# A streaming encoder layer on eight cores: the bias fetch moves behind the first row scales, weights are cast into an idle buffer, and ten of the last tile's weight units are loaded a phase sooner

## The chip, the cores and the metric

The kernel runs on all eight cores of one Trainium2 chip, with the batch divided among them and no traffic between cores. The metric is the device time of the slowest core in microseconds. Before the change it is 3283.24 us, the median of three runs (3282.46 to 3296.72 us).

## The reference, cut to what matters

One layer with two groups of sequences that share the weights. Each core has 4 prompt sequences of 2048 rows and 4 sample sequences of 16 rows.

```python
xn = rms_norm(x, norm_mix)
u, g, q, k, v = split(xn @ w_in)                # D_MODEL 1024 -> 2560 columns
uc = causal_conv(u); h = rg_lru(uc)             # width 512, gates, a scan over time
y_lru = gelu(g) * h
y_att = attend(q, k, v)                         # chunk band of 576 keys, learned bias table
x = x + concat(rms_norm(y_lru), rms_norm(y_att)) @ w_out
xn = rms_norm(x, norm_ffn)
x = x + (silu(xn @ w_gate) * (xn @ w_up)) @ w_down   # D_FF = 2816
y = rms_norm(x, norm_final)
```

The sample group attends 512 cached rows besides its own 16 and starts from a stored state. Weights arrive as float32; the matmuls use bfloat16.

## The kernel before, in words

**Tiles and phases.** A core has 17 tiles: 16 of 512 prompt rows (tiles 0 to 15) and one of 64 sample rows (tile 16). In phase `p` the mixing half (projections, recurrence, attention, output projection) of tile `p` runs beside the feed-forward half of tile `p-1`. Phase 0 is mixing alone, phase 16 is tile 15's feed-forward beside the sample tile's mixing, phase 17 is the sample tile's feed-forward alone, and what is left of the last norm is in phase 18. A phase has 66 slots (`NSLOTS`). `plan_of` gives the mixing steps of each slot: the squares of the first norm at slots 10 to 13, projections from slot 18, the first attention round at slot 34, the output projection `o` from slot 43. Feed-forward takes one chunk a slot: 44 gate and up chunks in turn ("gu", 8 matmuls each), then two halves of 11 down chunks. Every engine walks through the same phases and slots in its own program and waits on semaphores; the order on each engine is the order in which its code is written.

**Weights.** Feed-forward weights come in units of 512 KB in bfloat16 (a gate or up unit serves two chunks): 34 a phase, through a ring of `NFW` = 5 places in `fw`. The list `f_loads` holds them in order, and a unit may be loaded when the unit five places earlier has been used. Mixing weights go through a like ring of 5 in `mw`. In the first use they are cast from float32 on their way in, by a DMA that POOL issues (`cast_mixing` for the first 14 mixing units, `cast_direct` for the first 34 feed-forward units, 1 MB of float32 each). SP writes each cast unit back to the scratch tensor `wsc` in bfloat16 (`keep`, `mkeep`; semaphores `s_kept`, `s_mkept`), and all later phases load it from there, by DMAs of SP (`fw<-wsc`). Casts 5 to 33 wait also for the keep of the unit whose place they take. SP's list `order` is sorted by the slot in which each transfer is due.

**POOL.** Its program holds the set-up memsets, the bias fetch (`bias_tables`: the bias table goes by SP to `ext` in DRAM and comes back in Toeplitz form, behind a wait on `s_ext`), the reciprocal roots of all norms (`rsqrt`), parts of the recurrence, the casts, and the stores of `y`. The first `rsqrt` of tile 0 stands behind the bias fetch and the memsets. In phases 17 and 18 only `rsqrt` and stores are left on it.

**Buffers the change touches.** `hT` (22 rows of 512 bfloat16 per partition) holds the feed-forward product, written by VectorE at L1034 and first used in phase 1. `tmp` (through the view `ahead`), `upre`, `X[:, parity]` (cached keys and values pass through it in phase 16) and `ya` have their last use for the sample tile's mixing in phase 16.

PE's lines: L612 turns normed rows, L663 and L675 project, L684 gates, L713 and L741 attention, L782 output projection, L629 gate and up, L645 down. `f_loaded` is PE's wait for a feed-forward unit.

Of the kernel before, what the change touches and what calls it, by code (L numbers as in the profile page):

```python
# [7 lines left out]
BF16 = mybir.dt.bfloat16  # L8
# [24 lines left out]
NMIX = 14  # L33
NDIR = 34
# [116 lines left out]
def build(NSEQ, SEQ, NS, DSEQ=16):  # L151
# [79 lines left out]
    xload_at = {}  # L231
    for p in range(J + 2):
        for s in range(NSLOTS):
# [5 lines left out]
            if 1 <= p <= J:  # L239
                j, ck = p - 1, chunk(p - 1, s)  # L240
                if ck[0] in "gu":
                    take_f((ck[0], j, ck[1]), s % 4)
                    if ck[1] % 2 == 0:
                        f_loads.append([(j, ck[0], ck[1] // 2), (ck[0], j, ck[1] + 1), now + 2])
                else:
                    if ck[2] == 0:
                        for b in range(tiles[j]["nb"]):
                            take_f(("d", j, ck[1], b), b)
                    if ck[2] % 2 == 0:
                        i = ck[2] // 2  # L250
                        f_loads.append([(j, "dn", ck[1], i), 10 * j + 5 * ck[1] + i + 1 if i < 5 else
                                        ("d", j, ck[1], tiles[j]["nb"] - 1), now + (1 if i < 5 else 0)])
# [32 lines left out]
    direct_at = {(0, 40 + i): i for i in range(NFW)}  # L285
    direct_at |= {divmod(f_loads[i - NFW][2] - 1, NSLOTS): i for i in range(NFW, NDIR)}
# [12 lines left out]
    with ExitStack() as es:  # L299
# [200 lines left out]
        s_kept = [sem("kept%d" % i) for i in range(NFW)]  # L500
        s_m = [sem("m%d" % i) for i in range(NMW)]
# [17 lines left out]

        uv = lambda T, c: upre[:, c, 0:T["nseg"] * (3 + T["L"])].rearrange("p (s l) -> p s l", s=T["nseg"])  # L520
# [6 lines left out]
        xnew = lambda p, b: ahead[0:tiles[p]["nr"], b, :] if p >= 2 else X[0:tiles[p]["nr"], p, b, :]  # L527
        yv = lambda c: gbuf[:, c, :].bitcast(BF16)[:, 0:512]
# [51 lines left out]
        def _(pe):  # L580
# [12 lines left out]
            def f_loaded(*blk):  # L593
                i = fslot[blk]
                if i < NDIR:
                    pe.wait_ge(s_fc[i % NFW], 16 * (i // NFW + 1))
# [19 lines left out]
            def feed_forward(j, s):  # L616
                T = tiles[j]
                nb, nr, TS, ck = T["nb"], T["nr"], slice(0, T["ntok"]), chunk(j, s)
                if ck[0] in "gu":
# [4 lines left out]
                    if f % 2 == 0:  # L624
                        f_loaded(j, ck[0], f // 2)
                    wv = fw[:, fslot[j, ck[0], f // 2] % NFW, :].rearrange("p (k a c) -> p a k c", k=8, a=2)
# [393 lines left out]
        def _(v):  # L1020
            setup_vector(v)

            def feed_forward(j, s):
                T, ck, TS = tiles[j], chunk(j, s), slice(0, tiles[j]["ntok"])
                nb, nr = T["nb"], T["nr"]
                if ck[0] == "u":
# [6 lines left out]
                    wait_ffilled(v, ("u", j, f))  # L1033
                    v.scalar_tensor_tensor(out=hT[:, f, TS], in0=s0, scalar=0.5, in1=psF[tu][:, TS], op0=ALU.mult,  # L1034
# [188 lines left out]
        def _(g):  # L1223
# [127 lines left out]
            def cast_direct(i):  # L1351

                (_, *key), _, _ = f_loads[i]
                if i >= NFW:
# [5 lines left out]
                    g.wait_ge(s_kept[i % NFW], 16 * (i // NFW))  # L1360
                w = original(key)
                k, c = w.shape[1:]
                g.dma_start(out=fw[:, i % NFW, 0:k * c].rearrange("p (k c) -> p k c", k=k), in_=w).then_inc(s_fc[i % NFW], 16)
# [6 lines left out]

            for p in range(J + 2):
                for s in range(NSLOTS):
                    if (p, s) == (0, 33):
# [12 lines left out]
                    if p >= 2 and 1 <= s <= tiles[p - 2]["nb"]:  # L1386
                        store(p - 2, s - 1)
# [37 lines left out]
        def _(sp):  # L1425
            setup_sync(sp)

            for what, *x in order:
                if what == "f":
# [6 lines left out]
                    if x[0] - NFW < NDIR:  # L1436
                        sp.wait_ge(s_kept[x[0] % NFW], 16 * (x[0] // NFW))
                    w = scratch((kind, *at))
                    if j == 1:
                        kept = fslot[0, kind, *at]  # L1440
                        sp.wait_ge(s_kept[kept % NFW], 16 * (kept // NFW + 1))
                    sp.dma_start(out=fw[:, x[0] % NFW, 0:w.shape[1]], in_=w).then_inc(s_f[x[0] % NFW], 16)
                elif what == "keep":
                    (_, *key), _, _ = f_loads[x[0]]
                    w = scratch(key)
                    sp.wait_ge(s_fc[x[0] % NFW], 16 * (x[0] // NFW + 1))
                    sp.dma_start(out=w, in_=fw[:, x[0] % NFW, 0:w.shape[1]]).then_inc(s_kept[x[0] % NFW], 16)
# [87 lines left out]
```

## Time and profile before

| | us |
|---|---|
| median of three runs | 3283.24 |
| the profiled execution, its own time | 3273.79 |
| its span, core 1, the slowest | 3272.2 |
| span of the eight cores | 3251.9 to 3272.2 |
| TensorE busy in the span | 3091.7 (94%) |
| VectorE, ScalarE, POOL busy | 1613.2, 1463.0, 854.8 |
| bytes moved, mean rate | 569.45 MB, 174 GB/s |

The profile has one execution, of the slowest core. A group's busy time says how long an engine worked; the idle time in brackets behind a row, with its releaser, says what it waited for just before. Since TensorE is busy for 94% of the span, the places where it is not are few: the start, before its first feed-forward chunk; phase 1, in which every unit is cast; and the last 80 us.

### The profile page before, as it was taken

The page shows a single profiled execution, that of the slowest core. Times are in us where ns is not written, and L with a number is a line of the kernel's source. Part 1 is how long each engine was busy: PE and PEld are TensorE (multiplying, and loading weights), DVE is VectorE, ACT ScalarE, POOL GpSimd, SP SyncE. Part 2 cuts the span into 40 slices and gives each one's busy share as a digit, 9 for nine tenths or more (in the row PEclk, how much of TensorE's full clock was granted, in tenths as well). Part 3 has the DMA queues.
Part 4 walks back from the last instruction along what each step waited for, and adds up shares of the span by engine and source line. Part 5 has one row for each costly group of instructions (what it writes and reads, how often), then busy time and mean ns, then how long its engine had stood idle before and what let it go on. Part 6 is the DMA issues. An engine that isn't in the chain of part 4 may idle for free.

```text
span 3272.2 us, 58728 instructions; the slowest of 8 cores (3251.9 to 3272.2 us)
## 1 busy us (share of the span) xinstructions
PE 3091.7 (94%) x18298; PEld 1527.1 (47%) x18298; DVE 1613.2 (49%) x2422; ACT 1463.0 (45%) x2671; POOL 854.8 (26%) x1466
## 2 busy tenths in 40 slices
PE   4699899999999999999999999999999999999984
PEld 1345345454444545454444545444454545445442
DVE  4454454545555454555546464554646455553432
ACT  3345263452626354362626345272625526263331
POOL 4233131322313122231312122141223223132131
PEclk9899999999999999999999999999999999999996
DMA  9899966757555554755565464665556465554957
GB/s 165 173 192 209 202 163 158 203 135 199 161 171 162 166 182 113 220 167 171 162 182 173 124 212 132 188 177 166 182 150 198 126 201 154 171 177 119 274 157 222
DMA packets 198153, 569.45 MB, mean 174 GB/s; under 512 B 21528, under 2 KB 61024, under 8 KB 197856
## 3 DMA queue, kind: packets, MB, share of 16 engines
q1 hardware_dynamic: 124928, 436.84, 46.9%
q0 software_dynamic: 71616, 128.03, 16.2%
q8 instruction: 162, 2.65, 0.3%
q14 instruction: 135, 1.11, 0.1%
q10 hardware_dynamic: 1312, 0.81, 0.1%
HBM read 524.65 MB, written 68.24 MB: 181 GB/s over the span
## 4 chain that ended last, share of the span: by engine, by line
PE 85%; DMA 7%; issue 2%; POOL 2%; ACT 1%; DVE 1%; SPq 1%; ACTq 0%; DVEq 0%; POOLq 0%
PE psF L629 34%; PE psF L645 17%; PE psM L663 13%; PE psM L782 7%; PE psM L675 4%; DMA fw<-wsc 3%; PE psM L713 3%; PE psO L741 2%; PE psM L612 2%; PE psM L717 2%; DMA fw<-w_up 1%; PE psM L684 1%; PE psM L766 0%; DMA fw<-w_down 0%; DMA fw<-w_gate 0%
## 5 line engine op out<-in xcount | busy, mean ns | idle before, releaser
L629 PE MATMUL psF<-ffnT,fw 128*128 128x512 bf16 (+1 forms) x5984 | 1320.9, 372 | 53.6 <-DMA fw<-wsc 38.3
L629 PEld LDWEIGHTS psF<-ffnT,fw 128*128 128x128 bf16 x5984 | 562.5, 99 | 683.8 <-issue 72.4
L645 PE MATMUL psF<-fw,hT 128*128 128x512 bf16 (+1 forms) x2860 | 665.4, 381 | 8.7 <-DVE X L1042 4.7
L663 PE MATMUL psM<-actT,mw 128*128 128x512 bf16 (+1 forms) x2176 | 494.0, 371 | 5.0 <-ACT gbuf L859 3.3
L645 PEld LDWEIGHTS psF<-fw,hT 128*128 128x128 bf16 (+1 forms) x2860 | 271.7, 98 | 333.6 <-issue 46.0
L825 ACT ACTIVATE scr<-psF 128x512 f32<-128x512 f32 (+1 forms) x374 | 214.0, 572 | 459.7 <-PE psF L629 457.7
L1034 DVE SCALAR_TENSOR_TENSOR hT<-scr,psF 128x512 bf16<-128x512 f32 (+1 forms) x374 | 246.9, 660 | 254.9 <-PE psF L629 221.6
L1030 DVE SCALAR_TENSOR_TENSOR scr<-scr,psF 128x512 f32<-128x512 f32 (+1 forms) x374 | 244.8, 655 | 227.3 <-ACT scr L825 227.0
L944 ACT ACTIVATE pT<-psM 128x512 bf16<-128x512 f32 x464 | 252.2, 595 | 186.5 <-PE psM L717 175.3
L663 PEld LDWEIGHTS psM<-actT,mw 128*128 128x128 bf16 x2176 | 207.3, 98 | 255.2 <-issue 14.3
L1229 POOL TENSOR_SCALAR st<-st 128x1 f32<-128x1 f32 (+1 forms) x195 | 52.0, 267 | 1019.6 <-ACT xsb L977 538.6
L977 ACT ACTIVATE xsb<-X 128x1024 bf16<-128x1024 f32 (+1 forms) x65 | 68.7, 1057 | 363.9 <-DVE X L1165 363.9
L1165 DVE SCALAR_TENSOR_TENSOR X<-psM,st,X 128x512 f32<-128x512 f32 (+1 forms) x130 | 97.6, 751 | 257.3 <-PE psM L782 257.2
L713 PE MATMUL psM<-qT,kT 128*128 128x256 bf16 (+1 forms) x1188 | 188.1, 267 | 12.5 <-ACT upre L881 6.1
L1079 DVE SCALAR_TENSOR_TENSOR tmp<-upre,cst,tmp 128x512 f32<-128x512 f32 (+1 forms) x204 | 155.4, 762 | 22.7 <-DVE tmp L1075 0.5
L833 ACT ACTIVATE xsb<-X 128x1024 bf16<-128x1024 f32 (+1 forms) x65 | 68.1, 1050 | 204.3 <-DVE X L1042 204.3
L675 PE MATMUL psM<-mw,actT 128*128 128x512 bf16 (+1 forms) x656 | 155.0, 379 | 0.8 <-DMA mw<-wsc 0.8
L1061 DVE TENSOR_TENSOR ffnT<-psM,gains 128x1024 bf16<-128x1024 bf16 (+1 forms) x65 | 79.1, 1216 | 143.6 <-PE psM L612 143.6
L782 PE MATMUL psM<-mw,gbuf 128*128 128x512 bf16 (+1 forms) x520 | 134.3, 381 | 8.2 <-DMA mw<-w_out 4.2
L741 PEld LDWEIGHTS psO<-vext,pT 128*128 128x128 bf16 (+1 forms) x2308 | 105.3, 98 | 66.9 <-issue 13.7
L782 PE MATMUL psM<-mw,actT 128*128 128x512 bf16 (+1 forms) x520 | 134.3, 381 | 0.0
L1061 DVE TENSOR_TENSOR actT<-psM,gains 128x1024 bf16<-128x1024 bf16 (+2 forms) x130 | 121.5, 944 | 11.1 <-PE psM L766 10.6
(152 smaller groups left out, 3276.4 us busy)
## 6 DMA issues: line engine op xcount, KB each, us to landing
fw<-wsc SPq DMA_DIRECT2D x512, 512.0 KB, 5.7
mw<-wsc SPq DMA_DIRECT2D x234, 512.0 KB, 6.0
y_prompt<-X POOLq DMA_DIRECT2D x64, 512.0 KB, 7.8
tmp<-x_prompt POOLq DMA_DIRECT2D x56, 512.0 KB, 6.8
X<-x_prompt POOLq DMA_DIRECT2D x56, 512.0 KB, 5.4
wsc<-fw SPq DMA_DIRECT2D x32, 512.0 KB, 9.9
fw<-wsc SPq DMA_DIRECT2D x32, 256.0 KB, 3.2
wsc<-mw SPq DMA_DIRECT2D x14, 512.0 KB, 10.4
```

The costliest lines, as they stand in the source:

```text
L629: i = pe.matmul(psF[t][:, TS], lhsT=wv[:, f % 2, k, :], rhs=ffnT[:, k, TS], start=(k == 0), stop=(k == 7))
L645: i = pe.matmul(psF[t][0:nr, :], lhsT=hT[:, kf, b * 128:b * 128 + nr], rhs=wv[:, kf % 4, :], start=(kf == 0), stop=(kf == NF - 1))
L663: i = pe.matmul(psM[t][:, TS], lhsT=wv[:, m % 2, k, :], rhs=actT[:, k, TS], start=(k == 0), stop=(k == 7))
L675: i = pe.matmul(psM[t][0:nr, :], lhsT=actT[:, k, b * 128:b * 128 + nr], rhs=wv[:, k % 4, :], start=(k == 0), stop=(k == 7))
L713: i = pe.matmul(sv[0:nk, 2 * pair:2 * pair + 2, 0:ncol], lhsT=kT[:, hp, kcol:kcol + nk], rhs=qT[:, 2 * hp:2 * hp + 2, qs], start=(pair == ...
L741: i = pe.matmul(ov[0:w, jj, :], lhsT=pu[0:nk, jj * w:(jj + 1) * w], rhs=vext[0:nk, vb, hg * 4 + jj, 0:65], start=(fst and jj == 0), stop=( ...
L782: i = pe.matmul(psM[t][0:nr, :], lhsT=yT[:, b * 128:b * 128 + nr], rhs=wv[:, k % 2, half * 512:(half + 1) * 512], start=(k == 0), stop=(k ...
L825: a.activation(out=scr[:, f % 2, TS], in_=psF[fbank(("g", j, f))][:, TS], func=AF.Tanh, scale=0.5).then_inc(a_tanh, 1)
L944: a.activation(out=pT[:, U % 4, :], in_=psM[t][:], func=AF.Exp, scale=0.125).then_inc(m_taken[t], 1)
L1030: v.scalar_tensor_tensor(out=s0, in0=s0, scalar=1.0, in1=psF[tg][:, TS], op0=ALU.add, op1=ALU.mult).then_inc(f_taken[tg], 1)
L1034: v.scalar_tensor_tensor(out=hT[:, f, TS], in0=s0, scalar=0.5, in1=psF[tu][:, TS], op0=ALU.mult, op1=ALU.mult).then_inc(f_taken[tu], 1)
L1061: v.tensor_tensor(out=dst[:, :, b * 128:b * 128 + nr], in0=bf8(t)[:, 0:n, 0:nr], in1=gain.unsqueeze(2).to_broadcast([128, n, nr]), op=ALU. ...
```

## The change

1. `bias_tables(g)` leaves the set-up of POOL and is called in phase 0 at slot 14, behind the four `rsqrt` of tile 0.
2. Ten feed-forward units instead of five are cast in phase 0, at slots 29, 30, 36 and 39 to 45. Units 0 to 4 go into `hT`, rows 2 to 21 (`held`), units 5 to 9 into the ring; SP keeps the first five from `hT`. VectorE's write of `hT` row 2, 6, 10, 14 and 18 of tile 0 waits for the keep of the unit that lies there (`s_hkept`). The ring's counts move by one round.
3. The sample tile's gate and up units of chunks 0 to 9 (`NEX`), ten units, leave `f_loads`. POOL loads them from `wsc` in phase 16, slots 50 to 61, into four places of `tmp`, two of `upre`, three of `X` and one of `ya` (`load_early`). PE reads them there.
4. The stores of tile 15's `y` are called at slots 56 to 59 of phase 17, not 1 to 4.

```diff
-                    if ck[1] % 2 == 0:
+                    if ck[1] % 2 == 0 and j == J - 1 and ck[1] < NEX:
+                        early[ck[0], ck[1] // 2] = len(early)
+                    elif ck[1] % 2 == 0:
                         f_loads.append([(j, ck[0], ck[1] // 2), (ck[0], j, ck[1] + 1), now + 2])
...
-    direct_at = {(0, 40 + i): i for i in range(NFW)}
-    direct_at |= {divmod(f_loads[i - NFW][2] - 1, NSLOTS): i for i in range(NFW, NDIR)}
+    direct_at = {(0, (29, 30, 36, 39, 40, 41, 42, 43, 44, 45)[i]): i for i in range(2 * NFW)}
+    direct_at |= {divmod(f_loads[i - NFW][2] - 1, NSLOTS): i for i in range(2 * NFW, NDIR)}
...
             cast_mixing(g, 4)
-            bias_tables(g)
             g.memset(ones[:], 1.0).then_inc(u_half, 1)
...
+        held = lambda i: hT[:, 2 + 4 * i:6 + 4 * i, :].rearrange("p r c -> p (r c)")
+        fplace = lambda i: held(i) if i < NFW else fw[:, i % NFW, :]
...
+        early_places = ([ahead[:, b, :] for b in range(4)] + [upre_flat[:, 1024 * b:1024 * b + 1024] for b in range(2)] +
+                        [xlast[:, b, :] for b in (1, 2, 3)] + [ya[:, 1:3, :].rearrange("p a f -> p (a f)")])
...
+                    if j == J - 1 and f < NEX:
+                        n = early[ck[0], f // 2]
+                        pe.wait_ge(early_sem(n), early_count(n))
+                        place = early_place(n)
...
+                    if j == 0 and f % 4 == 2 and f < 2 + 4 * NFW:
+                        v.wait_ge(s_hkept[f // 4], 16)
                     v.scalar_tensor_tensor(out=hT[:, f, TS], in0=s0, scalar=0.5, in1=psF[tu][:, TS], op0=ALU.mult,
                                            op1=ALU.mult).then_inc(f_taken[tu], 1)
...
+            def load_early(n):
+
+                if n < 4:
+                    g.wait_ge(g_yl, 4 * J)
+                    g.wait_ge(g_y2, 4 * J)
+                    g.wait_ge(g_hp, 4 * J)
+                    g.wait_ge(g_w, GW[J])
+                elif n < 6:
+                    g.wait_ge(d_cv, 16 * J)
+                    g.wait_ge(g_w, GW[J])
+                elif n < 8:
+                    g.wait_ge(d_ck, 2 * NS)
+                else:
+                    g.wait_ge(a_cv, 4 * NS)
+                key = next(k for k, i in early.items() if i == n)
+                g.dma_start(out=early_place(n), in_=scratch(key)).then_inc(early_sem(n), 16)
...
+            early_at = {50: 4, 51: 5, 52: 0, 53: 1, 54: 2, 55: 3, 57: 6, 58: 7, 60: 8, 61: 9}
             for p in range(J + 2):
                 for s in range(NSLOTS):
+                    if (p, s) == (0, 14):
+                        bias_tables(g)
...
+                    if p == J - 1 and s in early_at:
+                        load_early(early_at[s])
...
-                    if p >= 2 and 1 <= s <= tiles[p - 2]["nb"]:
-                        store(p - 2, s - 1)
+                    s0 = 56 if p == J else 1
+                    if p >= 2 and s0 <= s < s0 + tiles[p - 2]["nb"]:
+                        store(p - 2, s - s0)
```

**POOL in phase 0, slots 29 to 39.** The order of POOL's instructions, before: `mw<-w_out` are the four output-projection units, L1298 to L1306 the recurrence.

```order
L429 DMA mw<-w_out 128x2x1024
L1270 COPY upre<-upre 128x3
L429 DMA mw<-w_out 128x2x1024
L1376 MEMSET biasT 64x8x64
L429 DMA mw<-w_out 128x2x1024
L1298 COPY hprev<-tmp 128x1
L1305 TENSOR_TENSOR y<-tmp 128x512
L1306 TENSOR_SCALAR gbuf<-tmp,gains 128x512
L1298 COPY hprev<-tmp 128x1
L1305 TENSOR_TENSOR y<-tmp 128x512
L1306 TENSOR_SCALAR gbuf<-tmp,gains 128x512
L429 DMA mw<-w_out 128x2x1024
```

And the changed kernel's, from the second of the four output-projection units on.

```order
L1385 DMA hT<-w_up 128x8x256
L1292 COPY upre<-upre 128x3
L432 DMA mw<-w_out 128x2x1024
L1419 MEMSET biasT 64x8x64
L432 DMA mw<-w_out 128x2x1024
...
L1385 DMA hT<-w_gate 128x8x256
L1320 COPY hprev<-tmp 128x1
L1327 TENSOR_TENSOR y<-tmp 128x512
L1328 TENSOR_SCALAR gbuf<-tmp,gains 128x512
L432 DMA mw<-w_out 128x2x1024
L1385 DMA hT<-w_up 128x8x256
```

One cast now stands ahead of the second output-projection unit (another, of `w_gate`, four instructions ahead of the first), one between the two recurrence steps ahead of the fourth, and one right behind it.

**POOL at the end of phase 16 and in phase 17,** before (`waits` names semaphores; L1229 and L1232 are `rsqrt`, L1320 to L1327 the attention scale).

```order
L1320 TENSOR_SCALAR st<-st 64x1 [waits a_sqA]
L1323 TENSOR_TENSOR st<-st,cst 64x1 [waits g_ta]
L1327 TENSOR_TENSOR st<-st 64x1 [waits g_sa,g_sql]
L1229 TENSOR_SCALAR st<-st 64x1 [waits a_sq2]
L1232 TENSOR_TENSOR st<-st,cst 64x1 [waits g_t2]
...
L1238 DMA y_prompt<-X 128x1024 [waits d_y]
L1229 TENSOR_SCALAR st<-st 128x1 [waits a_sq3]
L1232 TENSOR_TENSOR st<-st,cst 128x1 [waits g_t3]
L1238 DMA y_prompt<-X 128x1024 [waits d_y]
```

And in the changed kernel.

```order
L1403 DMA tmp<-wsc 128x2048 [waits g_yl,g_y2,g_hp,g_w] x2
L1342 TENSOR_SCALAR st<-st 64x1 [waits a_sqA]
L1345 TENSOR_TENSOR st<-st,cst 64x1 [waits g_ta]
L1349 TENSOR_TENSOR st<-st 64x1 [waits g_sa,g_sql]
L1403 DMA X<-wsc 128x2048 [waits d_ck] x2
L1403 DMA X<-wsc 128x2048 [waits a_cv]
L1403 DMA ya<-wsc 128x2048 [waits a_cv]
L1251 TENSOR_SCALAR st<-st 64x1 [waits a_sq2]
...
L1251 TENSOR_SCALAR st<-st 128x1 [waits a_sq3]
L1254 TENSOR_TENSOR st<-st,cst 128x1 [waits g_t3]
L1260 DMA y_prompt<-X 128x1024 [waits d_y] x4
```

Four loads stand between the attention scale and the second norm's `rsqrt`; six more stand ahead of the attention scale, between the memsets of `pT`. The four stores of `y` stand together behind the fourth `rsqrt`, with nothing between them and it.

## Rows read from the trace of the kernel before

**Rows 1.** The page, part 1: busy time, share, instructions.
```profile
PE 3091.7 (94%) x18298; PEld 1527.1 (47%) x18298; DVE 1613.2 (49%) x2422; ACT 1463.0 (45%) x2671; POOL 854.8 (26%) x1466
```
**Rows 2.** Chain of waits in order of time, 0 to 600: start, us, what.
```profile
6.07 13.14 DMA ext<-scr
19.74 0.87 POOL biasT L415
...
23.64 3.45 POOL qT L452
...
38.00 14.68 PE psM L663 x56
...
102.99 12.93 DMA mw<-w_out
...
154.76 16.07 PE psF L629 x64
```
**Rows 3.** Timeline of ScalarE and POOL, first 30 us; last: idle before, releaser.
```profile
16.07 1.04 ACT L843 ACTIVATE xsb<-X 128x1024 bf16<-128x1024 f32 x1
...
22.69 0.12 POOL L446 MEMSET ones<- 128x2 bf16 x1
...
27.18 0.19 POOL L1229 TENSOR_SCALAR st<-st 128x1 f32<-128x1 f32 x1
```
**Rows 4.** Timeline of SP, 29 to 46: keeps, issued as casts land.
```profile
31.08 0.32 SPq L1451 DMA_DIRECT2D wsc<-mw  x1
...
37.12 0.32 SPq L1451 DMA_DIRECT2D wsc<-mw  x1
...
44.80 0.32 SPq L1451 DMA_DIRECT2D wsc<-mw  x1
```
**Rows 5.** DMA issues of 0 to 20: KB each, median us to landing.
```profile
X<-x_prompt SPq DMA_DIRECT2D x4, 512.0 KB, 13.1
```
**Rows 6.** Windows: length, busy us of PE, PEld, DVE, ACT, POOL, clock, DMA share, GB/s.
```profile
90.00:100.00 10.00, 7.84 (x55) 3.96 (x53) 6.53 (x10) 8.25 (x14) 4.13 (x4) 1.00 0.39 64
210.00:230.00 20.00, 17.23 (x81) 7.68 (x80) 6.11 (x9) 12.17 (x21) 6.13 (x7) 1.00 1.15 183
3155.00:3190.00 35.00, 35.00 (x213) 15.95 (x212) 8.14 (x16) 4.79 (x14) 3.03 (x11) 0.99 0.31 98
3190.00:3205.00 15.00, 5.83 (x106) 4.98 (x104) 9.30 (x20) 5.49 (x15) 7.47 (x12) 0.62 0.91 255
3205.00:3253.00 48.00, 26.93 (x285) 17.81 (x286) 7.54 (x32) 3.36 (x15) 0.00 (x0) 0.59 0.95 291
```
**Rows 7.** Timeline of PE around the first output projection.
```profile
116.27 1.87 PE L782 MATMUL psM<-mw,gbuf 128*128 128x512 bf16 x4 [4.20 <-DMA mw<-w_out]
```
**Rows 8.** Waits of PE, 155 to 300: us in total, times, longest.
```profile
PE psF L629 <- DMA fw<-w_up: 8.7, 6, 2.8
```
**Rows 9.** DMA issues of 150 to 350.
```profile
wsc<-fw SPq DMA_DIRECT2D x32, 512.0 KB, 9.9
...
fw<-w_gate POOLq DMA_DIRECT2D x8, 512.0 KB, 19.3
```
**Rows 10.** Waits of PE, 340 to 400.
```profile
PE psF L629 <- DMA fw<-wsc: 12.7, 3, 6.7
```
**Rows 11.** Timeline of PE from 3173 to the end.
```profile
3173.92 1.90 PE L645 MATMUL psF<-fw,hT 128*128 128x512 bf16 x8
...
3200.37 2.29 PE L629 MATMUL psF<-ffnT,fw 128*128 128x64 bf16 x40 [3.31 <-DVE scr L1030]
...
3239.38 1.88 PE L645 MATMUL psF<-fw,hT 128*64 128x512 bf16 x4 [0.86 <-DMA fw<-wsc]
...
3253.76 1.46 PE L645 MATMUL psF<-fw,hT 128*64 128x512 bf16 x6 [0.23 <-DMA fw<-wsc]
```
**Rows 12.** Timeline of VectorE and POOL, 3192 to 3201.
```profile
3198.80 1.28 DVE L1048 SCALAR_TENSOR_TENSOR X<-X,st,gfin 128x1024 f32<-128x1024 f32 x1 [0.87 <-POOL st L1232]
3200.01 0.21 DVE L1030 SCALAR_TENSOR_TENSOR scr<-scr,psF 128x64 f32<-128x64 f32 x1
...
3194.34 0.66 POOL L1238 DMA_DIRECT2D y_prompt<-X  x1
```
**Rows 13.** Timeline of POOL, 3172 to 3182.
```profile
3181.71 0.19 POOL L1229 TENSOR_SCALAR st<-st 64x1 f32<-64x1 f32 x1 [9.51 <-ACT xsb L977]
```

More of the change, by code:

```diff
@@ L33 @@
 NMIX = 14
+NEX = 10
 NDIR = 34
@@ L229, in take_m @@
         mn[mlast] += 1
-    xload_at = {}
+    xload_at, early = {}, {}
     for p in range(J + 2):
@@ L500, in build @@
         s_kept = [sem("kept%d" % i) for i in range(NFW)]
+        s_hc = [sem("hcast%d" % i) for i in range(NFW)]
+        s_hkept = [sem("hkept%d" % i) for i in range(NFW)]
         s_m = [sem("m%d" % i) for i in range(NMW)]
@@ L527, in build @@
         xnew = lambda p, b: ahead[0:tiles[p]["nr"], b, :] if p >= 2 else X[0:tiles[p]["nr"], p, b, :]
+        upre_flat, xlast = upre[:].rearrange("p c l -> p (c l)"), X[:, (J - 1) % 2, :, :]
+        early_places = ([ahead[:, b, :] for b in range(4)] + [upre_flat[:, 1024 * b:1024 * b + 1024] for b in range(2)] +
+                        [xlast[:, b, :] for b in (1, 2, 3)] + [ya[:, 1:3, :].rearrange("p a f -> p (a f)")])
+        early_sem = lambda i: s_hc[i] if i < NFW else s_mc[i - NFW]
+        early_count = lambda i: 32 if i < NFW else 16 * (len(range(i - NFW, NMIX, NMW)) + 1)
+        early_place = lambda i: early_places[i].bitcast(BF16)
         yv = lambda c: gbuf[:, c, :].bitcast(BF16)[:, 0:512]
@@ L594, in f_loaded @@
                 i = fslot[blk]
-                if i < NDIR:
-                    pe.wait_ge(s_fc[i % NFW], 16 * (i // NFW + 1))
+                if i < NFW:
+                    pe.wait_ge(s_hc[i], 16)
+                elif i < NDIR:
+                    pe.wait_ge(s_fc[i % NFW], 16 * (i // NFW))
                 else:
@@ L623, in feed_forward @@
                             wait_taken(pe, ("t2", j, b))
-                    if f % 2 == 0:
-                        f_loaded(j, ck[0], f // 2)
-                    wv = fw[:, fslot[j, ck[0], f // 2] % NFW, :].rearrange("p (k a c) -> p a k c", k=8, a=2)
+                    if j == J - 1 and f < NEX:
[3 more added lines that the diff above has]
+                    else:
+                        if f % 2 == 0:
+                            f_loaded(j, ck[0], f // 2)
+                        place = fplace(fslot[j, ck[0], f // 2])
+                    wv = place.rearrange("p (k a c) -> p a k c", k=8, a=2)
                     t = f_free((ck[0], j, f))
@@ L1359, in cast_direct @@
                         wait_ffilled(g, last)
-                    g.wait_ge(s_kept[i % NFW], 16 * (i // NFW))
+                    g.wait_ge(s_kept[i % NFW], 16 * (i // NFW - 1))
                 w = original(key)
                 k, c = w.shape[1:]
-                g.dma_start(out=fw[:, i % NFW, 0:k * c].rearrange("p (k c) -> p k c", k=k), in_=w).then_inc(s_fc[i % NFW], 16)
+                g.dma_start(out=fplace(i)[:, 0:k * c].rearrange("p (k c) -> p k c", k=k), in_=w).then_inc(
+                    s_hc[i] if i < NFW else s_fc[i % NFW], 16)
+            def load_early(n):
[9 more added lines that the diff above has]
+                    g.wait_ge(d_ck, 2 * NS)
+                else:
+                    g.wait_ge(a_cv, 4 * NS)
+                key = next(k for k, i in early.items() if i == n)
+                g.dma_start(out=early_place(n), in_=scratch(key)).then_inc(early_sem(n), 16)
             def clear(p, u):
@@ L1440, in _ @@
                         kept = fslot[0, kind, *at]
-                        sp.wait_ge(s_kept[kept % NFW], 16 * (kept // NFW + 1))
+                        if kept < NFW:
+                            sp.wait_ge(s_hkept[kept], 16)
+                        else:
+                            sp.wait_ge(s_kept[kept % NFW], 16 * (kept // NFW))
                     sp.dma_start(out=fw[:, x[0] % NFW, 0:w.shape[1]], in_=w).then_inc(s_f[x[0] % NFW], 16)
@@ L1445, in _ @@
                     w = scratch(key)
-                    sp.wait_ge(s_fc[x[0] % NFW], 16 * (x[0] // NFW + 1))
-                    sp.dma_start(out=w, in_=fw[:, x[0] % NFW, 0:w.shape[1]]).then_inc(s_kept[x[0] % NFW], 16)
+                    if x[0] < NFW:
+                        sp.wait_ge(s_hc[x[0]], 16)
+                    else:
+                        sp.wait_ge(s_fc[x[0] % NFW], 16 * (x[0] // NFW))
+                    sp.dma_start(out=w, in_=fplace(x[0])[:, 0:w.shape[1]]).then_inc(
+                        s_hkept[x[0]] if x[0] < NFW else s_kept[x[0] % NFW], 16)
                 elif what == "mkeep":
```

4 lines of the change are left out of this document (2 added, 2 removed).

## The prediction, written before the changed kernel ran

> **What bounds the kernel now.** I read the page's busy times first: TensorE works 94% of the span [rows 1], so a change that adds or removes no matmul can gain only where TensorE stands. I then read the chain of waits, the windows and TensorE's waits for the three places where it stands.
>
> The start. The chain [rows 2] runs through the bias table's trip to DRAM (6.07 to 19.2 us), POOL's issue of the fetch, POOL's memsets up to 27.1 us, and only then the first scale. TensorE projects from 38.00 us and starts the feed-forward at 154.76 us. ScalarE had two squares done at 16.1 and 17.1 us [rows 3]; the first scale came at 27.18 us.
>
> Phase 1. TensorE waits 8.7 us in six pieces for casts of `w_up` [rows 8]; the DMA share there is above 1, at 183 GB/s [rows 6], and a `w_gate` cast takes 19.3 us to land [rows 9]. At the border to phase 2 it waits 12.7 us more, now for reloads [rows 10].
>
> The end. From 3205 to 3253 us the DMA engines are busy to 0.95 at 291 GB/s, and TensorE works 26.93 of 48 us [rows 6]: the sample tile has 64 rows, its matmuls are short, and its weights set the pace. In the 35 us ahead of that the DMA engines are busy to 0.31 and TensorE has no gap.
>
> **The change part by part.**
>
> *Bias fetch behind the first scales.* POOL's wait for `ext` and the issue go. The memsets that followed took from 22.69 to 27.1, 4.4 us [rows 2, 3]. They now start at 8.7 us, where the last set-up cast has been issued, and end at 13.1, so the first scale waits for ScalarE's first square at 16.1: 27.18 less 16.2 is 11 us sooner. Rows 3 and 4 of tile 0's squares need the third and fourth `X`, issued by 6 us and landing 13.1 us later [rows 5], about 19, just in time. Projections would then start at 27. Their weights: cast units land at 31.1, 37.1 and 44.8 us [rows 4]; with 1.73 us a projection the third unit is wanted at 34, the fourth at 37.4, the fifth after the first gates, near 48. All fit, with nothing to spare on the fourth. The fetch itself is issued near 23 and lands long before slot 34, so it costs nothing. If casts did not fit, this part would be worth nothing; that is the lower end, 11 the upper.
>
> *Ten casts in phase 0.* Three casts (units 0, 1, 2) now stand in POOL's queue ahead of the fourth output-projection unit, for which TensorE already waits 4.20 us [rows 7] after a landing of 12.93 us [rows 2]. Casts land 6.0 us apart [rows 4]. Two of the three fall on the lightly used stretch (share 0.39 at 90 to 100 us [rows 6]); the third is issued some 4 us ahead of the unit that matters. It delays it by 0 to 6 us; I take 3, the middle, since the light stretch absorbs part. The issues, near 0.9 us each as the bias fetch's 0.87 [rows 2], lie in POOL's waits. Start as a whole: 11 less 3 is **8 us** (0 to 11).
>
> *Phase 1.* It starts with ten units at hand. Cast 10 is asked for when unit 5 is used, chunk slot 11, some 22 us into the phase, and is wanted at slot 20, some 20 us later: a landing of 19.3 [rows 9] fits barely. From slot 18 on mixing shares TensorE, a ring of five lasts over 30 us, and the queue has five casts (30 us of cast time) less to carry. Of the 8.7 us I expect about 2 to stay: **6.5 us** (3 to 8.7). VectorE's new wait: keep 0 is issued about 5 us ahead of the phase (after four reloads), takes 9.9 us [rows 9], and is wanted at slot 5, 10 us into it. Cover some 5 us; if it is gone, VectorE holds the banks and TensorE stands for what is over. The 12.7 us at the border stay: the last casts and keeps there are spaced by the ring and by TensorE, as before.
>
> *Ten early units.* In phase 16 POOL issues 5.24 MB more in about 25 us. Two down chunks use a unit of 0.524 MB in about 3.6 us (8 matmuls take 1.90 with their tail [rows 11]), some 146 GB/s; the stretch moved 98 GB/s [rows 6], since ring loads ran ahead. That 98 and the new 150 (5.24 MB in 35 us) make 248, under the 291 seen later, so this is hidden; the ring's five places cover a doubled landing. Four of the issues precede the second norm's `rsqrt`, which waited 9.51 us [rows 13]; at 0.66 us each [rows 12] they take 2.6 of it.
>
> In phase 17 the first 20 chunks find their units there, but VectorE's adds and final scalings still hold the banks: TensorE went on at 3200.37 [rows 11], behind the fourth scaling [rows 12]. The `rsqrt`s no longer stand behind stores, and half of the gaps of 0.87 us goes: 1.1 us sooner, 3199.3. Five chunks take 2.29 us [rows 11], so slot 22, which frees the first ring place, comes 14 or 15 chunks later, near 3206. Until then the five ring units have landed and DMA is nearly idle, which is lost time. Left are 17 full and two half units, 9.44 MB; at 291 GB/s [rows 6] 32.4 us, so the last byte is there at 3238.4 and TensorE's last matmuls start near 3240.5, against 3253.76 [rows 11]. TensorE's own pace is close: 44 down matmuls at 1.88/4 us are 20.7 us, at the lower clock, against 19.8 us for their units. I take **13 us**. Bounds: 9, if the last part is bound by both in turn, and 16, if the first part goes quicker. A rule of the Trainium skill speaks of that rate: DMA: Bandwidth & Descriptors, Specifications, gives an HBM limit per core of about 358 GB/s; by it the remainder would take an estimated 26.4 us and the gain would be 19. The rows show 291 with share 0.95, and the sum goes by them.
>
> *The late stores.* Behind the fourth `rsqrt` POOL has nothing else in phase 17, so slots 56 to 59 delay nothing: the four stores go out together at about 3198 to 3201, where before they went at 3194.34 to 3200.65. So this edit does not do what it says; it acts through the `rsqrt`s alone, counted above. The 2.1 MB fall into the idle time of the ring: no cost.
>
> **The sum.** 8 + 6.5 + 13 = 27.5 us less. Against the profiled execution's own 3273.8 that is 3246.3; its runs' median stands 9.5 us above it, so I predict 3283.2 - 27.5 = **3256 us**.
>
> **The rivals.**
> *Casts pace the start (chance 0.17).* The casts of `w_in` already keep the DMA queue full from 10 to 60 us, so an earlier first scale meets later weights. For it: 6.0 to 7.7 us a unit [rows 4] against 3.5 us of projections a unit. Against: the chain [rows 2] shows engines, not casts, between 38 and 103. Start gains 2, not 8: 3262.
> *The stalls of phase 1 move (0.10).* The keeps of ten units go out in one burst and the casts behind them land late. For it: share 1.15 [rows 6]. Phase 1 gains nothing: 3262.5.
> *More than forecast (0.10).* No delay of the fourth `w_out` unit (3), phase 1 clean (2), half of the 12.7 us at the border [rows 10] gone (6): 3245.
> *Slower (0.05).* The cast queue is first in, first out, and the last `w_out` unit stands behind three casts more. If each adds 7.7 us, the larger spacing in [rows 4], that is 23 us on TensorE's wait at L782, and the casts take the 11 us at the start too. Left are 6.5 and 13: 3287. It decides from 6.5 us a cast on, with nothing gained at the start. The 0.39 share at 90 to 100 us speaks against it. The Trainium skill bears on it (DMA: Bandwidth & Descriptors, Queues, rings and completion order): each DMA engine takes its queue rows in turn by packets, and within a row descriptors are consumed in ring order. By that rule SP's reloads pass, but a cast cannot pass another.
> The rest, 0.58, is the forecast.
>
> **How the numbers follow.** A measurement of this kernel can tell about 0.5%, 16 us, from no change. Faster by more than that: the forecast and the larger gain nearly whole and most of the two rivals at 3262, 0.84. Within 0.5%: the rest of these and part of the slower case, 0.12. Slower: 0.04. The range, 3238 to 3271, holds the forecast with the bounds of its terms (0 to 11, 3 to 8.7, 9 to 16), and the rivals at 3245 and 3262 with the spread of the runs; the slower case is left out.
>
> **What would show it.** In the changed profile: the first scale near 16 us and L663 from 27; L782's wait for `w_out` at 5 to 9 us; the first L629 near 147; waits for `w_up` under 3 us in phase 1; no wait of VectorE on `wsc<-hT`; no gap of TensorE at 3130 to 3160 of the old time that was not there; in phase 17 chunks 5 to 22 without waits for DMA, then waits to the end, and 50 to 54 us from the first 64-column matmul to the last, not 65. The forecast is wrong if L663 starts after 33, if the last phase is longer than 57 us, or if the stores go out at its end.

## The result, and the profile after

The changed kernel is faster by 0.4%: the ratio of its runs to those of the kernel before is 0.996 (95% interval 0.9942 to 0.9979), some 13 us, where the prediction had 27.5. The median over all its 20 executions is 3287.79 us (before: 3284.22 of 20) and says little, since in nine of them the cores of one die or of both ran at a lower clock, as they do in executions of any kernel. In three others one pair of neighbouring cores had a mean granted clock of 0.973 to 0.975 instead of 0.981 or more. The profiled execution (3288.61 us) is one of these three: its pair had a granted clock of 0.81 for 161 us of phase 1 (last section), which makes an execution some 20 us longer. The eight executions that had neither took 3263.0 to 3267.1 us, median 3264.0. The ratio has the three with a pair in it. Where both kernels ran once more side by side and executions with a pair are left out, the medians are 3266.7 and 3282.6: 16 us, still well short of 27.5. Because of the pair, the phases below are compared as medians over the eight cores, and in cores 2 to 7.

In the changed kernel TensorE's lines are L626 (turns normed rows), L683 and L695 (project), L704 (gates), L802 (output projection), L649 (gate and up) and L665 (down).

The busy times of the page, against [rows 1]: as many weight loads as before, so the same matmuls.

```profile
PE 3097.1 (94%) x17964; PEld 1534.0 (47%) x18298; DVE 1614.8 (49%) x2422; ACT 1463.8 (45%) x2671; POOL 859.0 (26%) x1476
```

Spans of the cores:

```profile
core 0: 3287.1 us, clock 0.975
core 1: 3284.4 us, clock 0.975
core 2: 3258.1 us, clock 0.982
core 3: 3249.2 us, clock 0.986
core 4: 3257.9 us, clock 0.984
core 5: 3253.9 us, clock 0.984
core 6: 3262.5 us, clock 0.983
core 7: 3259.8 us, clock 0.985
```

Read from the first gate or up matmul of each phase, median of the eight cores of one execution each:

| us | before | changed | predicted |
|---|---|---|---|
| first feed-forward chunk | 154.7 | 161.0 (+6.3) | -8 |
| phase 1 | 207.4 | 200.7 (-6.7) | -6.5 |
| phases 2, 3 and 16 | 195.6, 197.3, 162.1 | 198.9, 198.3, 163.1 (+5.3) | 0 |
| last phase, first to last weight load | 62.2 | 52.2 (-10.0) | -13 |
| after the last weight load | 17.6 | 18.4 (+0.8) | 0 |

The rows add up to -4.3 us between these two executions; that of before (3273.79) is 6 to 9 us quicker than the medians of its executions without a pair (3280.2 to 3283.1), which makes up most of the difference to the 13 and 16 above. Which phase of before's profiled execution was the short one is not shown, so a row of this table can be off by some microseconds.

**The start.** Timeline of POOL, core 2, 17 to 26 us, against [rows 3]:

```profile
18.17 0.18 POOL L1251 TENSOR_SCALAR st<-st 128x1 f32<-128x1 f32 x1 [5.10 <-ACT xsb L863]
...
22.49 0.19 POOL L1251 TENSOR_SCALAR st<-st 128x1 f32<-128x1 f32 x1 [2.15 <-ACT xsb L863]
...
24.93 0.95 POOL L418 DMA_DIRECT2D biasT<-ext  x1
```

Chain of waits of core 2, 0 to 170 us, against [rows 2]:

```profile
29.33 14.52 PE psM L683 x56
...
94.68 26.88 DMA mw<-w_out
121.91 3.57 PE psM L802 x8
...
160.04 10.14 PE psF L649 x38
```

The first part did what it says: the first scale comes at 18.2 us in every core, where before it came at 25.1 to 28.1, projections start at 29.3 us instead of 36 to 39, and the fourth output-projection unit is issued at 94.7 instead of 101.6 us in core 2. Then 26.88 us pass before it is there, where it took 11.6 before (12.93 in core 1, [rows 2]). The waits of PE in core 2, 0 to 170 us (in total, times, longest):

```profile
PE psM L802 <- DMA mw<-w_out: 16.7, 1, 16.7
PE psM L683 <- DMA mw<-w_in: 6.2, 3, 4.3
```

The first is 16.7 to 19.9 us in every core, mean 18.4, against 3.5 before (1.5 to 4.9; [rows 7] is the 4.20 of core 1). Issue 6.9 us sooner (core 2), wait 14.9 us longer (mean of the cores): 8.0 us later, which is what cores 2 to 7 show for their first chunk (153.4 to 161.3). Windows of core 2, with the columns of [rows 6]:

```profile
60.00:90.00 30.00, 21.86 (x94) 8.67 (x93) 18.89 (x25) 21.33 (x33) 19.55 (x21) 0.81 1.04 181
90.00:100.00 10.00, 8.60 (x81) 4.95 (x80) 3.99 (x10) 5.55 (x11) 7.26 (x8) 0.90 1.04 179
...
110.00:120.00 10.00, 0.00 (x0) 0.00 (x0) 0.00 (x0) 0.00 (x0) 0.00 (x0) 0.50 1.12 201
```

The lightly used stretch of [rows 6], on which the prediction put two casts, is gone: share 1.04 for 0.39 (0.32 in this core). From 110 to 120 us no engine of the core computes anything.

**The end.** Timeline of PE, core 4, from the last phase on, against [rows 11]:

```profile
3187.75 0.86 PE L649 MATMUL psF<-ffnT,tmp 128*128 128x64 bf16 x16
...
3197.28 1.87 PE L649 MATMUL psF<-ffnT,upre 128*128 128x64 bf16 x32 [2.60 <-DVE scr L1050]
3198.96 2.34 PE L649 MATMUL psF<-ffnT,X 128*128 128x64 bf16 x40
...
3202.39 3.09 PE L649 MATMUL psF<-ffnT,fw 128*128 128x64 bf16 x72
3209.51 1.39 PE L649 MATMUL psF<-ffnT,fw 128*128 128x64 bf16 x24 [4.03 <-DMA fw<-wsc]
...
3233.52 6.59 PE L665 MATMUL psF<-fw,hT 128*64 128x512 bf16 x22 [2.15 <-DMA fw<-wsc]
```

TensorE goes through the early units and the ring's five without waiting for a transfer, and meets the first DMA wait at 3209.51. From there the units set the pace, as the windows of core 4 say:

```profile
3187.00:3200.00 13.00, 6.59 (x121) 5.63 (x119) 9.69 (x20) 5.26 (x14) 7.82 (x12) 0.72 0.49 174
3200.00:3210.00 10.00, 5.91 (x131) 5.60 (x129) 3.61 (x17) 2.01 (x9) 0.00 (x0) 0.84 0.70 186
3210.00:3220.00 10.00, 5.21 (x89) 4.65 (x86) 2.66 (x12) 1.34 (x6) 0.00 (x0) 0.50 0.98 309
```

The stores are issued at 3195.56 (three) and 3197.56 us: together and at once, not late.

### The profile page after: what moved, and what is told of

Read it like the earlier page. It is cut to its first block, busy times and chain, and to the rows that moved or that the text cites. A ratio compares the mean times of both kernels' runs of the same rounds, so it can differ in the third digit from the quotient of the medians.

```text
span 3287.1 us, 58413 instructions; the slowest of 8 cores (3249.2 to 3287.1 us)
## 1 busy us (share of the span) xinstructions
PE 3097.1 (94%) x17964; PEld 1534.0 (47%) x18298; DVE 1614.8 (49%) x2422; ACT 1463.8 (45%) x2671; POOL 859.0 (26%) x1476
## 3 DMA queue, kind: packets, MB, share of 16 engines
q0 software_dynamic: 73056, 133.27, 16.7%
## 4 chain that ended last, share of the span: by engine, by line
PE 87%; DMA 5%; issue 3%; ACT 2%; DVE 1%; POOL 1%; SPq 0%; ACTq 0%; DVEq 0%; POOLq 0%
PE psF L649 36%; PE psF L665 16%; PE psM L683 13%; PE psM L802 7%; PE psM L695 4%; PE psM L733 3%; DMA fw<-wsc 3%; PE psO L761 2%; PE psM L626 2%; PE psM L737 2%; PE psM L704 1%; DMA mw<-w_out 1%; PE psM L786 0%; DMA X<-x_prompt 0%; DVE X L1064 0%
## 5 line engine op out<-in xcount | busy, mean ns | idle before, releaser
L649 PE MATMUL psF<-ffnT,fw 128*128 128x512 bf16 (+1 forms) x5593 | 1281.2, 377 | 34.9 <-DMA fw<-wsc 25.6
L649 PEld LDWEIGHTS psF<-ffnT,fw 128*128 128x128 bf16 x5744 | 548.2, 99 | 650.8 <-issue 75.9
L665 PE MATMUL psF<-fw,hT 128*128 128x512 bf16 (+1 forms) x2772 | 652.3, 381 | 15.4 <-DMA fw<-wsc 5.2
L683 PE MATMUL psM<-actT,mw 128*128 128x512 bf16 (+1 forms) x2121 | 497.1, 374 | 14.9 <-DMA mw<-w_in 5.2
L665 PEld LDWEIGHTS psF<-fw,hT 128*128 128x128 bf16 (+1 forms) x2860 | 271.7, 98 | 336.1 <-issue 51.7
L683 PEld LDWEIGHTS psM<-actT,mw 128*128 128x128 bf16 x2176 | 208.7, 99 | 266.5 <-issue 41.4
L733 PE MATMUL psM<-qT,kT 128*128 128x256 bf16 (+1 forms) x1188 | 190.2, 269 | 12.3 <-ACT upre L901 6.1
L695 PE MATMUL psM<-mw,actT 128*128 128x512 bf16 (+1 forms) x655 | 157.0, 383 | 2.3 <-DMA mw<-wsc 2.3
L802 PE MATMUL psM<-mw,gbuf 128*128 128x512 bf16 (+1 forms) x499 | 130.8, 383 | 23.2 <-DMA mw<-w_out 17.9
L802 PE MATMUL psM<-mw,actT 128*128 128x512 bf16 (+1 forms) x520 | 135.5, 383 | 0.2
L1165 DVE RECIPROCAL st<-psO 128x4 f32<-128x4 f32 x129 | 23.5, 182 | 213.8 <-PE psO L761 213.8
```

Of the source, the lines that this page charges most:

```text
L649: i = pe.matmul(psF[t][:, TS], lhsT=wv[:, f % 2, k, :], rhs=ffnT[:, k, TS], start=(k == 0), stop=(k == 7))
L665: i = pe.matmul(psF[t][0:nr, :], lhsT=hT[:, kf, b * 128:b * 128 + nr], rhs=wv[:, kf % 4, :], start=(kf == 0), stop=(kf == NF - 1))
L683: i = pe.matmul(psM[t][:, TS], lhsT=wv[:, m % 2, k, :], rhs=actT[:, k, TS], start=(k == 0), stop=(k == 7))
L695: i = pe.matmul(psM[t][0:nr, :], lhsT=actT[:, k, b * 128:b * 128 + nr], rhs=wv[:, k % 4, :], start=(k == 0), stop=(k == 7))
L733: i = pe.matmul(sv[0:nk, 2 * pair:2 * pair + 2, 0:ncol], lhsT=kT[:, hp, kcol:kcol + nk], rhs=qT[:, 2 * hp:2 * hp + 2, qs], start=(pair == ...
L802: i = pe.matmul(psM[t][0:nr, :], lhsT=yT[:, b * 128:b * 128 + nr], rhs=wv[:, k % 2, half * 512:(half + 1) * 512], start=(k == 0), stop=(k ...
```

## The experiments

Two theories after the result. **T**: the three casts ahead of the fourth output-projection unit, in a queue that is first in, first out, cost the start some 15 us. **R**: the start is short of DMA bandwidth as a whole, and the wait would only move. Times are given as the ratio to the kernel before on the same chip with its interval, and in brackets the median of the executions in which every core's mean clock was 0.98 or more. For the kernel before that median is 3280.2 beside the first four experiments with a letter a (a1 to a4), 3283.1 beside a5, b1, b2 and c1, and 3282.6 beside the three with a d. Executions with a pair are in the ratios, and how many there are differs from kernel to kernel, so small differences are better read from the brackets.

**All ten casts behind the unit** (a1_casts_behind).

```diff
-    direct_at = {(0, (29, 30, 36, 39, 40, 41, 42, 43, 44, 45)[i]): i for i in range(2 * NFW)}
+    direct_at = {(0, (40, 41, 42, 43, 44, 45, 46, 47, 48, 49)[i]): i for i in range(2 * NFW)}
```

> The changed kernel, but all ten casts of feed-forward units in phase 0 stand behind the fourth output-projection unit on POOL (slots 40 to 49). Theory T (the three casts ahead of that unit are first in the cast queue and delay it by some 15 us): TensorE's wait at L802 for mw<-w_out falls from 17-20 us to under 6, the first feed-forward chunk stands at 146 to 149 us (161 in the changed kernel), phase 1 stays near 199 us, time 13 us under the changed kernel, 3251. Rival R (the start is short of DMA bandwidth as a whole, whoever is first): the wait only moves to another place, the first chunk stays after 157 and the time within 4 us of the changed kernel.

Measured: 0.9921 (0.9886 to 0.9956) (3250.1). L802 waits 3.7 us in the mean (2.9 to 5.0), the first chunk is at 147.0, phase 1 takes 198.0. T holds and R falls: no other wait took the 15 us (`mw<-w_in` takes 5.7 us in the mean, 6.2 in the changed kernel). Two windows of its core 2, to be held against the same two above:

```profile
60.00:90.00 30.00, 22.36 (x110) 10.01 (x111) 17.48 (x24) 21.92 (x34) 17.00 (x19) 0.89 0.96 183
90.00:100.00 10.00, 7.80 (x85) 4.73 (x84) 4.46 (x11) 6.75 (x14) 7.22 (x8) 1.00 0.79 260
```

**Two ahead** (a2_two_ahead): the same line with slots 29, 30, 40 to 47.

> The changed kernel with two casts (units 0 and 1) ahead of the fourth output-projection unit, the other eight behind it (slots 40 to 47). Theory T with about 6 us for each cast ahead: the wait at L802 is about 6 us shorter than in the changed kernel (11 to 14 us), first chunk near 155. If the first two fall on a light stretch and cost nothing, as the prediction had it, the wait is under 6 and the first chunk near 147. Rival R: no difference from the changed kernel.

Measured: 0.9895 (0.9861 to 0.9928) (3253.0). Wait 7.7 us in the mean (3.7 to 12.7), first chunk 151.2: between the two numbers expected. Two casts cost 4 us of wait, the third 10.7 more. The time is no different from that with all ten behind, within the intervals.

**One ahead, close to the unit** (c1_one_ahead_late): slots 36, 40 to 48.

> The changed kernel with one cast alone (unit 0, at slot 36, some 4 us ahead of the fourth w_out unit), the other nine behind that unit. Measured so far: the wait at L802 is 3 to 5 us with none ahead, 4 to 13 with two ahead (slots 29, 30), 17 to 20 with three. Theory B (backlog: a cast ahead costs its full time only while the queue is full): alone at 91 us it finds the queue empty and costs its remaining part, 2 to 5 us: wait 6 to 9, first chunk at 149 to 152. Theory P (the place just ahead of the unit makes the cost, about 10 us for the third cast): wait 12 to 15, first chunk at 156 to 158.

Measured: 0.9909 (0.9891 to 0.9926) (3255.1). Wait 8.4 us in the mean (4.3 to 12.0), first chunk 152.8. The wait is in theory B's band, the chunk 0.8 over it and far from P's. So the place just ahead costs one cast, about 5 us, and no 10. What differs is what the queue still had to do when that cast was issued: the unit ahead of it, the third of `w_out`, landed at most 1.5 us after the issue here, and 12 to 17 us after it in the changed kernel. A cast issued into a nearly empty queue uses the 4 us up to the issue of the unit; one issued behind such a backlog uses none of them.

The DMA issues show it. In the changed kernel's core 2, each in a window around its issue (issue at 37.97, 78.70, 90.89 and 94.68 us; KB each, us to landing):

```profile
mw<-w_in POOLq DMA_DIRECT2D x1, 512.0 KB, 18.8
...
mw<-w_out POOLq DMA_DIRECT2D x1, 512.0 KB, 24.8
...
hT<-w_gate POOLq DMA_DIRECT2D x1, 512.0 KB, 27.8
...
mw<-w_out POOLq DMA_DIRECT2D x1, 512.0 KB, 26.9
```

The landings are then 56.8, 103.5, 118.7 and 121.6 us, in the order of issue. With all ten behind (issues at 78.68 and 94.81):

```profile
mw<-w_out POOLq DMA_DIRECT2D x1, 512.0 KB, 13.3
...
mw<-w_out POOLq DMA_DIRECT2D x1, 512.0 KB, 11.9
```

Here the third unit has landed at 92.0 us, before the fourth is issued; the queue was empty for 2.8 us, and that is all the slack it had. In all eight cores it was empty there, for 3 to 5 us.

**The casts with the old start** (a5_casts_old_start): `bias_tables(g)` back in POOL's set-up, the rest as changed.

```diff
             cast_mixing(g, 4)
+            bias_tables(g)
             g.memset(ones[:], 1.0).then_inc(u_half, 1)
...
-                    if (p, s) == (0, 14):
-                        bias_tables(g)
```

> The changed kernel with the bias fetch back in POOL's set-up: three casts ahead of the fourth w_out unit, but projections from 38 us as before. If the lightly used stretch of the kernel before (share 0.39 at 90 to 100 us) takes the first two casts, as the prediction had it, the wait at its output projection is 5 to 10 us and the first chunk at 156 to 160. Theory B with a later start: the queue holds three casts more than before, 18 us, of which the lighter stretch takes some 6: wait 10 to 15, first chunk at 162 to 166.

Measured: 0.9948 (0.9929 to 0.9966) (3266.4). Wait 11.0 us in the mean (4.9 to 15.2), first chunk 163.4, and no wait for `mw<-w_in` in any core. The three casts cost 7.5 us of wait, not 3, with the old start too. The landings say which of them: the third `w_out` unit lands at 103.1 us in the mean of the cores (94.8 before), 0.6 us after the issue of the fourth, so the light stretch did take the first two casts, as the prediction had it. The third one then takes 14.7 us, and the fourth unit lands at 123.3. In the changed kernel that unit is issued 7.6 us sooner and lands at 122.4: with three casts ahead the queue sets this time, and not the start. In core 2 its issue reads (issued at 101.62):

```profile
mw<-w_out POOLq DMA_DIRECT2D x1, 512.0 KB, 19.0
```

**The bias fetch alone** (a3_bias_alone): the kernel before with only that move.

> The kernel before with the bias fetch alone moved to slot 14. Theory T: projections start at 29 us instead of 38, no cast is added, L782 waits for mw<-w_out under 6 us, first chunk at 146 to 149 (154.7 before), later phases as before: 7 us less than before, 3277. Rival R (casts of w_in and w_out pace the start): TensorE gives back what it gained in waits for mw<-w_in and mw<-w_out, first chunk after 152, at most 2 us gained.

Measured: 0.9971 (0.9945 to 0.9997) (3274.4). First chunk 146.2 us, wait for `w_out` 3.6, phase 1 206.7. As theory T had it.

Taken together, first chunk in us:

| | bias fetch in set-up | behind the first scales |
|---|---|---|
| no cast ahead | 154.7 | 146.2 (147.0 with ten casts behind) |
| three casts ahead | 163.4 | 161.0 |

With casts ahead the sooner start is worth 2.4 us instead of 8.5 (0.7 against a second execution of the changed kernel, 162.7).

**Without the early units** (a4_no_early_units): `NEX = 0` and no call of `load_early`.

> The changed kernel without its early loads (the sample tile's first ten gate and up units go through the ring again, as before). If the early units are worth the 11 us that the two traces show in the last phase, the first 64-column matmul to the last takes 60 to 65 us again (51 in the changed kernel) and the kernel is 11 us slower than the changed one. If phase 16 pays for the early loads (1 us there), that phase is 1 us shorter.

Measured: 0.9961 (0.9937 to 0.9985) (3274.9, against 3264.0). The last phase takes 64.2 us from the first to the last weight load, 12 us more than in the changed kernel; phase 16 is 0.5 us shorter and the time behind the last weight load 0.8 (17.6). Net 11 us, as expected. The ratio is that of the changed kernel, 0.996, since none of the executions in it has a pair, and three of those in the changed kernel's have. The 0.8 us at the end are POOL's drain (its `DRAIN` instruction at the end of the program): 8.32 us in the kernel before and here, 9.14 in every kernel with early units, in all cores.

**Stores truly late** (b1_stores_at_half), and **stores as before** (b2_stores_as_before: `s0 = 1`).

```diff
+                    if (p, s) == (J, 56):
+                        g.wait_ge(p_dn, 10 * J - 5)
                     if p >= 2 and s0 <= s < s0 + tiles[p - 2]["nb"]:
                         store(p - 2, s - s0)
```

> The changed kernel, but the stores of tile 15's y wait also until TensorE has done half of the last tile's down chunks, so that they really go out late (about 3225 us instead of 3196). If the stores' 2.1 MB take bandwidth from the last tile's units, the last phase is up to 7 us shorter; if they fall into time in which the ring has nothing to load, as the prediction had it, it is the same within 1.5 us. Rival: they end after the last store of y_sample and make the end 2 to 5 us longer.

> The changed kernel with the four stores back at slots 1 to 4 of phase 17. By the prediction they delay the reciprocal roots and with them TensorE by 1.1 us, and nothing else: last phase 1 us longer than in the changed kernel, time the same within 2 us. Rival: if early stores compete with the units, the last phase is 3 us or more longer.

Measured: late 0.9960 (0.9945 to 0.9975) (3270.4), as before 0.9943 (0.9928 to 0.9958) (3266.2). The last phase takes 55.0 and 53.6 us (52.2 and, once more, 53.2 in the changed kernel). So the roots are worth 0.4 to 1.4 us, no more than two executions of the changed kernel differ by, and the 1.1 expected is neither shown nor ruled out. Really late stores are no gain but cost 2 to 3 us. The windows of the late ones, core 4, say why:

```profile
3190.00:3210.00 20.00, 10.20 (x208) 9.56 (x209) 9.77 (x32) 3.11 (x15) 3.15 (x4) 0.67 0.28 80
3210.00:3225.00 15.00, 9.25 (x108) 6.78 (x108) 2.88 (x13) 1.34 (x6) 0.00 (x0) 0.55 0.94 288
3225.00:3245.00 20.00, 10.02 (x34) 3.26 (x32) 0.93 (x2) 0.00 (x0) 2.19 (x4) 0.83 0.92 278
```

The DMA engines idle (0.28) where the stores used to go, and the stores then share the last 20 us with the down units, for which TensorE waits 8.5 us in this core instead of 4.0.

**Once more, side by side, and one try beyond** (d0_changed_again, d1_behind_again, d2_x_later). The last was meant to move tile 1's `X` loads on SP from ahead of the fourth `w_out` unit to behind the write-backs:

```diff
-    order += [(xload_at[1, b] - NSLOTS // 2, -1, b, ("x", b)) for b in range(tiles[1]["nb"])]
+    order += [(xload_at[1, b] - NSLOTS // 4, -1, b, ("x", b)) for b in range(tiles[1]["nb"])]
```

> The changed kernel itself once more, beside the next two on the same chip, so that they are compared in one call: first chunk at 161 us, last phase 52 us; 13 to 17 us under the kernel before.

> The kernel with all ten casts behind the fourth w_out unit once more: 13 to 15 us under the changed kernel in the same call (its first chunk at 147 instead of 161 us).

> The kernel with all ten casts behind, and on SP the loads of tile 1's X, 2 MB issued at 92 us just ahead of the fourth w_out unit, moved behind the write-backs of the w_out units. If they share the DMA engines with that unit and delay it, L802's wait falls from 3 to 5 us to 0 to 2 and the first chunk stands at 144 us: 2 to 3 us under the kernel with all casts behind. Rival: a cast's pace is its own, whatever SP moves beside it: no change of the wait, 147.

Measured: changed 0.9954 (0.9939 to 0.9969) (3266.7), all behind 0.9897 (0.9883 to 0.9911) (3248.6), `X` later 0.9917 (0.9901 to 0.9933) (3253.4). First chunks at 162.7, 148.7 and 146.4 us, waits for `w_out` 18.8, 3.8 and 3.5. The second is, by the medians, 18 us under the changed kernel, somewhat more than the 13 to 15 expected, and 34 us under the kernel before. Moving `X` left the wait as it was, and the 2.3 us at the first chunk are of the size of the 1.7 between two executions of the same kernel (147.0 and 148.7); the whole is 5 us slower, with intervals that overlap. But this does not show that a cast's pace is its own. The edit moved three of the four loads: one still goes out at 91.17 us (core 2), and the three write-backs follow it at once, so beside the fourth unit SP still moves some 2 MB. The unit is issued into an empty queue in both kernels and takes 12.8 and 13.0 us in the mean, twice the 6.1 of a cast in the hardware section below. Whether SP's traffic makes the difference stays open.

The kernel with all ten casts behind the fourth `w_out` unit is faster than the changed kernel and than the kernel before.

## Why the prediction missed

**The start is the step that failed.** The prediction took "11 less 3". The 11 were 8.5. The first scale came at 18.2, not at 16: ScalarE's first square, done at 16.1 in the kernel before (core 1), was now done at 17.9. The third scale came at 22.5, behind the third square, which did not wait for `X` (all four had landed by 20.2) but for TensorE, which was turning the first rows until 21.1 us.

The 3, for the delay of the fourth `w_out` unit, was the mis-sized term: the wait grew by 14.9 us. Two errors are in it. First, the price of the two casts that were to fall on the lightly used stretch was read from a window of the kernel before, share 0.39, and that window was what the old start left. With the old start the stretch takes them, as the casts with the old start showed. The same change moved all casts of `w_in` 7 us closer to the set-up casts, which still land at 42 us: a unit of `w_in` issued at 37.97 then took 18.8 us to land, where the one issued at 44.59 before took 9.2, and in no core did the queue empty again before the fourth `w_out` unit. The third unit lands at 105.8 us in the mean, 10.9 us after the fourth is issued. Second, the third cast was taken at 3 us, the middle of 0 to 6; issued behind a backlog, it cost 7.5 us of wait with the old start, and 10.7 more than two casts with the new one. Parts of a change were priced one by one on the old timetable; together they cost 6 us more than apart (161.0, against 154.7 - 8.5 + 8.7 = 154.9).

Two of the rivals named this. The casts did pace the start, once three more of them stood ahead: the sooner start was then worth 2.4 us, near the 2 given there. Without them it kept its 8.5, so the casts of `w_in` alone, which that rival named, do not. And the mechanism of the slower case, the last `w_out` unit behind three casts, is what happened, at 5 us of wait a cast instead of the 7.7 it reckoned. The time did not end slower since phase 1 and the end kept their gains. The page of the Trainium skill cited with it (DMA: Bandwidth & Descriptors, Queues, rings and completion order) has it that descriptors of one row are consumed in ring order; the landings of the weight casts of core 2, in the order of issue in every kernel above, agree. The price of a cast follows from no rule of order; it is what the landings show.

**Phase 1: right.** -6.7 in the median and -6.1 in cores 2 to 7, for 6.5. No core but one (1.3 us) waits for `w_up` any more, and VectorE has no wait for a write-back. Among the other kernels with ten early casts it takes 197.8 to 201.7 us, with a delayed start and without, and 206.7 with the bias fetch alone, so the gain is that of the casts.

**The border to phase 2: perhaps missed by 3 us.** Its waits were to stay as they were. They grew: PE's waits for `fw<-wsc` and `fw<-w_down` from 330 to 420 us are 12.3 us in the mean of the cores (7.2 and 6.5 in core 2) for 9.2 before, and phases 2 and 3 are 4.3 us longer by medians. But with the bias fetch alone, and no early cast, the waits are 10.6 us and phase 2 takes 197.2. Among the kernels with ten casts it takes 196.6 to 200.8 us, before 195.6. So 0 to 5 us come back there; that the casts are the cause is not shown.

**The end: mechanism right, size 3 us off.** "50 to 54 us from first to last" was 50.1 to 54.0. But the 65 it was held against was one core's; the mean of before's eight was 62.5, and 0.8 us came behind the last weight load, in POOL's drain. Of the rate: the windows of the last phase show 309 GB/s at most over 10 us, 272 and 288 in others, so the 291 of the rows was the better number. By the limit of 358 GB/s that the Trainium skill gives (DMA: Bandwidth & Descriptors, Specifications) the end would have gained 19; the trace does not bear that out. That the late stores do nothing by themselves was right within 1 us. That stores at 3196 us do no harm because the DMA engines have time there agrees with the really late ones, which leave these engines idle there and cost 2 to 3 us at the end.

The sum with the measured terms is +6.3 (start), -6.7 (phase 1), +4.3 (phases 2 and 3), +1.0 (phase 16), -9.2 (end): -4.3 between the two profiled executions, of which before's was a quick one. Against the 16 us between executions without a pair, the start is the term that is missing: with the casts behind the unit the same kernel is 34 us under the kernel before.

## What to carry to other kernels

Before a transfer is put ahead of another in a first-in, first-out queue, find out when that queue is empty in the new timetable, not in the old: add up the landings from the last time it was empty. A part that makes the start sooner and a part that uses the gap in front of it must be priced together. Work that nothing waits for yet belongs behind the last transfer that something does wait for, even if a few microseconds of an idle window are lost by it: here that was worth 14 and 18 us in two comparisons, as much as the whole change.

## What the runs showed of the hardware

- A casting DMA of 1 MB float32 to bfloat16 issued by POOL into an empty queue landed in 6.1 and 5.8 us (kernel before, core 2, issues at 70.64 and 79.25 us). The one issued at 101.56 us, into an empty queue too, took 11.6, beside four `X` loads and three write-backs of SP issued from 98.04 on; that these are the cause is not shown. In the changed kernel's full queue the landings of such casts from 83 to 142 us were 3 to 7 us apart, but for one of 15 us (103.5 to 118.7), beside which SP's four `X` loads, issued from 92.83 on, and its write-backs ran.
- In cores 0 and 1 of the profiled execution the granted clock read 0.81 for 161.1 us, from 170.6 and 170.8 us on, 8 to 10 us after their first feed-forward chunk. That is neither 1.2 GHz (0.5) nor 2.4, and it is the only stretch with a reading other than these two; TensorE was busy for 8.4 and 9.1 of the 10 us ahead of it, and all through. Windows of core 0, in it and behind it:

```profile
175.00:325.00 150.00, 148.10 (x715) 68.15 (x727) 68.19 (x99) 72.04 (x125) 47.60 (x62) 0.81 0.87 169
335.00:360.00 25.00, 24.57 (x156) 12.28 (x158) 11.71 (x19) 7.24 (x16) 7.09 (x14) 1.00 0.85 146
```

A group of that core by shape, 175 to 325 us (mean ns of one behind the busy time):

```profile
L649 PE MATMUL psF<-ffnT,fw 128*128 128x512 bf16 x267 | 75.5, 436 | 0.5
```

A matmul took 436 ns there and 379 at 400 to 550 us. Phase 1 took 222.8 and 224.5 us in those two cores, 194.8 to 200.9 in the other six. Three other profiled executions show it in the same pair for 160 to 161 us (the bias fetch alone, with a break of some 3 us; all casts behind; the changed kernel once more), and executions of the kernel before have pairs with the same mean clock, 0.973 to 0.975. It came in some executions of a kernel and not in others. It needs neither the long wait for `w_out` (the kernel with all casts behind has none) nor the ten early casts (the bias fetch alone has none); its cause is open.
